# Six of sixteen low-part subtractions of h computed by GpSimd instead of VectorE in the opening stage of a hybrid decoder layer

## The chip, the cores and the metric

The kernel runs on all eight NeuronCores of one Trainium2 chip. Each core computes 128 of the 1024 output rows. The metric is the device time in microseconds of the slowest core; a program is over when its last core is. A core has five engines with queues of their own: TensorE (PE in the profile, PEld for its weight loads), VectorE (DVE), ScalarE (ACT), GpSimd (POOL) and SyncE (SP, which here only issues DMAs).

## What is computed

```
mod = silu(c) @ w_ada + b_ada ;  shift, scale, gate = split(mod)
h   = layernorm(x) * (1 + scale) + shift            # (1024, 2048)
proj = h @ w_in                                     # (2048 -> 7168)
rq, rk, rv, rg, hq, hf, hi, hg = split(proj)
ret = retention(rotary(rq), rotary(rk), rv) ; hgo = hgrn2(hq, hf, hi)
mixed = [rmsnorm(ret)*silu(rg) | rmsnorm(hgo)*norm_w*silu(hg)]
x   = layernorm(alpha*x + gate * (mixed @ w_out)) * ln_w + ln_b
```

Every large product is made in float32 accuracy from two parts per operand: a high part rounded to the matmul's type (fp32r) and a low part, the difference. A product is three matmuls: high*high, high*low, low*high. So each tile of h needs h_hi (a rounding copy) and h_lo (a subtraction) before TensorE can use it.

## The kernel before, in words

The whole of h, transposed, lies in SBUF as 16 k tiles of 128 partitions by 1024 columns: `h_hi[:, k, :]` and `h_lo[:, k, :]`. In a **first stage** each core normalises x and turns it (up to about 44 us), and then goes through k = 0 to 15, with everything spread over five engines whose order is written out by hand:

- SP issues the loads: 32 blocks of `w_mod`, 1 MB each, into seven buffers (four `ada_in` and, once they are free, three `x_in` tiles), two for each k, and between them the first weight tiles of `w_in`, 256 KB each, into a ring of eight slots. A load of a block waits until VectorE has used what lay in its buffer (`ada_used`).
- VectorE makes each block into one column of shift or scale (`mod_column`, L1548: a multiplication of two 128x2048 operands with a running sum). `mod_column(2k)` is the shift and `mod_column(2k+1)` the scale of tile k.
- ScalarE then makes the modulated tile (L1132) and its high part (L1134, `h_made`), and the high parts of the weights (L1124, `w_hi`).
- VectorE makes the low part of the tile, `low_h(k)` (L1578, `h_ready`), a 128x1024 subtraction of two SBUF operands; it stands one k later in VectorE's order: `mod_column(2k)`, `low_h(k-1)`, `mod_column(2k+1)`, and for even k one `w_lo` (L1569), the low part of a weight tile, behind these.
- GpSimd makes the low part of one weight tile for each pair of k (`pool_lo(("early", 0, kp))`, L2122, 128x512). That is all that it does in this part of the stage.
- TensorE waits for `h_ready` and works off tile k: 12 matmuls into `main` for the forget gate (`first_forget`, 512 columns each) and 21 of 256 columns into four other banks (`early_values`).

When tile 15 is done, TensorE goes on with the remaining column blocks of the projection, whose weights come through the same ring: a load waits for the matmuls that free its slot.

In the program's listing `tt` is a tensor_tensor instruction of the engine in whose block it stands.

Of the kernel before, what the change touches and what calls it, by code (L numbers as in the profile page):

```python
# [19 lines left out]
ALU = mybir.AluOpType  # L20
F32 = mybir.dt.float32
# [6 lines left out]
NT, NK = T // P, D // P  # L28
# [169 lines left out]
SPLIT_ORDER += [("out", 0, j) for j in range(OUT_LEAD, len(OUT_ORDER))]  # L198

LO_ON_POOL = 4  # L200
OWN_LO_ON_POOL = 3
LO_POOL_UNITS = []

SPLIT_NO, USED_NO, LO_NO = {}, {}, {}
for _step in SPLIT_ORDER:
    _kind, _u, _n = _step
    SPLIT_NO[_step] = len(SPLIT_NO) + 1
    _on_pool = (_kind == "early" or _kind == "out" and _n % LO_ON_POOL == LO_ON_POOL - 1
                or _kind == "own" and _u in LO_POOL_UNITS and _n % OWN_LO_ON_POOL == OWN_LO_ON_POOL - 1)
    _engine = "pool" if _on_pool else "dve"  # L210
# [90 lines left out]
def hymba_layer(nc, x, c, positions, core_tab, w_mod, w_gate, b_ada, w_in, lb_logits, hg_norm_w, w_out, ln_w, ln_b, out):  # L301
# [6 lines left out]
    def place(name, at, shape, dt=F32):  # L308
        size = (int(np.prod(shape[1:])) * (1 if dt == U8 else 4) + 31) // 32 * 32
        assert start + at + size <= nc.sbuf_usable_end, (name, start + at + size - nc.sbuf_usable_end)  # L310
        return nc.alloc_sbuf_tensor_at(name, list(shape), dt, offset=start + at), at + size
# [3 lines left out]
    h_hi, at = place("h_hi", 0, [P, NK, T], F32R)  # L315
    h_lo, at = place("h_lo", at, [P, NK, T], F32R)
# [3 lines left out]
    lnx_t = place("lnx_t", H_LO, [P, NK, T])[0]  # L320
# [151 lines left out]
    def sem(name):  # L472
        return ctx.enter_context(nc.semaphore(name))
# [10 lines left out]
    lb_ready, ln_ready = sem("lb_ready"), sem("ln_ready")  # L484
    cond_spread, cond_placed, ada_used, scale_bias = sem("cond_spread"), sem("cond_placed"), sem("ada_used"), sem("scale_bias")
    angle_ready, trig_ready = sem("angle_ready"), sem("trig_ready")
    h_made, h_ready = sem("h_made"), sem("h_ready")
    w_loaded = [sem(f"w_loaded{i}") for i in range(OUT_RING + XE_SLOTS)]
    w_hi_ready, w_used = sem("w_hi_ready"), sem("w_used")
    w_lo_ready = {"dve": sem("w_lo_ready"), "pool": sem("w_lo_ready_pool")}  # L490
# [30 lines left out]
    def ring_slot(step):  # L521

        if step[0] == "out":
            slot = OUT_SLOTS[step[2] % OUT_RING]
            earlier = OUT_FIRST // RING if slot < RING else int(slot < RING + STEPS - XE_SLOTS)
            return slot, 16 * (earlier + step[2] // OUT_RING + 1)
        if step[0] == "own" and step[1] == LAST_OWN:
            return (OUT_RING if step[2] < XE_SLOTS else RING - XE_SLOTS) + step[2], 16
        i = RING_NO[step]
        return i % RING, 16 * (i // RING + 1)  # L530
# [33 lines left out]
    def raw_of(step):  # L564
        if step[0] == "x":
            return x_raw[:, step[2] % XSLOTS, :]
        return slot_of(ring_slot(step)[0], w_raw, ew_raw, tw_raw, xw_raw, kx_raw, xe_raw)

    def low_of(step):
        if step[0] == "x":  # L570
            return x_low[:, step[2] % XSLOTS, :]
        return slot_of(ring_slot(step)[0], w_low, ew_low, tw_low, xw_low, kx_low, xe_low)

    def high_of(step):
        if step[0] == "x":
            return x_high[:, step[2] % XSLOTS, :]
        return slot_of(ring_slot(step)[0], w_high, ew_high, tw_high, xw_high, kx_high, xe_high)
# [9 lines left out]
    def wait_lo(engine, step):  # L587
        engine.wait_ge(w_lo_ready[LO_NO[step][0]], LO_NO[step][1])
# [126 lines left out]
    def _(pe):  # L715
        def mm(*a, **k):
            return nc.tensor.matmul(*a, skip_group_check=True, **k)  # L717
# [63 lines left out]
        def first_forget(k):  # L781

            step = ("all", 0, k // 2)
            slot, _ = ring_slot(step)
            wait_lo(pe, step)
            if k == 0:
                pe.wait_ge(x_placed, 4 * NT)
            pe.wait_ge(h_ready, k + 1)
            for b in range(4):
                at = (k % 2) * W + b // 2 * P  # L790
                for i, (wp, hp) in enumerate(PARTS):
                    last = mm(main[:, b, :], w_part[wp][:, slot, at:at + P], h_part[hp][:, k, b % 2 * 512:(b % 2 + 1) * 512],
                              start=(k == 0 and i == 0), stop=(k == NK - 1 and i == 2))
                if k == NK - 1:
                    last.then_inc(bank_done[b], 1)
            if k % 2 and k < NK - 1:
                last.then_inc(w_used, 1)
# [213 lines left out]
        for k in range(NK):  # L1011
            first_forget(k)
            early_values(k)
# [56 lines left out]
    def _(act):  # L1070
# [64 lines left out]
        for step in RING_STEPS[NK:START_SPLITS]:  # L1135
            w_hi(step)

        act.wait_ge(h_ready, NK)

        def make_trig():  # L1140
            act.wait_ge(angle_ready, 1)
# [365 lines left out]
    def _(dve):  # L1507
        tt, ts, stt = nc.vector.tensor_tensor, nc.vector.tensor_scalar, nc.vector.scalar_tensor_tensor
# [65 lines left out]
                    w_lo(step)  # L1574

        def low_h(k):
            dve.wait_ge(h_made, k + 1)
            tt(h_lo[:, k, :], lnx_t[:, k, :], h_hi[:, k, :].bitcast(F32), ALU.subtract).then_inc(h_ready, 1)  # L1578

        for k in range(NK):  # L1580
            mod_column(2 * k)
            if k:
                low_h(k - 1)
            mod_column(2 * k + 1)
            if k % 2 == 0:
                split_lo(RING_STEPS[k:k + 2])
        low_h(NK - 1)
        split_lo(RING_STEPS[NK:START_SPLITS])

        ts(minus_mean, x_mean, -1.0, None, ALU.mult)  # L1590
        tt(zeta_rstd, zeta, x_rstd_all[:, 0:NPRE].unsqueeze(2).broadcast_to([P, NPRE, RET_HEADS]),
           ALU.mult).then_inc(zeta_ready, 1)
        dve.wait_ge(h_ready, NK)

        def gate_add(i):

# [391 lines left out]
    def _(pool):  # L1988
        tt, gts = nc.gpsimd.tensor_tensor, nc.gpsimd.tensor_scalar
# [129 lines left out]
        def pool_lo(step):  # L2119

            pool.wait_ge(w_hi_ready, SPLIT_NO[step])
            tt(low_of(step), raw_of(step), high_of(step).bitcast(F32), ALU.subtract).then_inc(w_lo_ready["pool"], 1)  # L2122

        for kp in range(STEPS):
            pool_lo(("early", 0, kp))

        for u, (kind, i, _, _) in enumerate(UNIT):
            if u in LO_POOL_UNITS:
                for kp in range(OWN_LO_ON_POOL - 1, STEPS, OWN_LO_ON_POOL):
                    pool_lo(("own", u, kp))  # L2130
            if kind in ("hq", "hi"):
                decay_keys(i)
                level_products(i)
            elif (kind, i) == ("rk", 0):
                make_angles()
                load_decays()
            elif (kind, i) == ("rk", 1):
                rotate_keys(0)
                rotate_queries(0)
                weight_keys()  # L2140
                centre(0)
                centre(1)
            elif (kind, i) == ("rg", 2):
                rotate_keys(1)
                rotate_queries(1)
            elif kind == "g":
                for k in range(NK):
                    if k and k + 2 < NK:
                        centre(k + 2)
                    if k == 2:  # L2150
                        pool.wait_ge(own_done, OWN_NO[OWN_NAME["own", LAST_OWN]])
                        pool.dma_start(x_own[:], x_t[:, NPRE, :]).then_inc(late_in, 16)
                    for step in SPLITS_AT[u, k]:
                        if LO_NO[step][0] == "pool":
                            pool_lo(step)
# [34 lines left out]
```

## Time and profile before

| | us |
|---|---|
| median of 3 runs | 869.43 (866.99 to 870.19) |
| profiled execution, time | 875.86 |
| profiled execution, span of its slowest core (6) | 874.0 |
| spans of cores 0 to 7 in it | 868.7, 871.0, 869.8, 873.4, 867.0, 864.1, 874.0, 871.1 |
| TensorE busy on core 6 | 802.8 (92%) |
| VectorE busy on core 6 | 544.6 (62%) |
| GpSimd busy on core 6 | 193.6 (22%) |

The spans run from the first to the last instruction of a core. In a timeline a line gives the start, the duration, the engine, the program line, the operation and its operands, and in brackets the idle time of the engine ahead of it with what ended that. An instruction that is stalled after it has started shows the stall as a longer duration. Consecutive instructions of VectorE overlap by some 0.08 us in the records, so distances between starts are the better measure of what each costs.

### The profile page before, as it was taken

Reading aid. Unit: us, or ns where it says so; the run is one execution under the profiler, and the core shown is the slowest. Engines: PE = TensorE matmul, PEld = TensorE weight load, DVE = VectorE, ACT = ScalarE, POOL = GpSimd, SP = SyncE. Lnnn points to the kernel's source line nnn. Section 1 sums busy time; section 2 is a strip of 40 time slices with the busy share of each in tenths; the row PEclk is TensorE's granted clock in tenths of the full one; section 3 lists DMA queues with packets and bytes.
Section 4 is the critical chain, followed back from the end, with each engine's and each line's share of the span. In section 5 each row is a group of like instructions: output and inputs, shape, how many; then the busy total and the mean of one; then the engine's idle time right before and its main releaser. Section 6 shows DMA issues by size and latency. Waiting matters only on the chain.

```text
span 874.0 us, 13192 instructions; the slowest of 8 cores (864.1 to 874.0 us)
## 1 busy us (share of the span) xinstructions
PE 802.8 (92%) x5201; PEld 732.3 (84%) x5201; DVE 544.6 (62%) x821; ACT 393.7 (45%) x660; POOL 193.6 (22%) x207
## 2 busy tenths in 40 slices
PE   2659887799999999999999999999999999999993
PEld 2648776788899988899888999999999888888882
DVE  4599988548546744337442384455648658774878
ACT  3744353673156312462224623225356555553770
POOL 3510111006002400006000051364111523320340
PEclk9968999989999999999999999999999988999888
DMA  8999998555545546544434344454466554542992
GB/s 276 333 331 335 337 326 262 147 142 128 132 117 144 124 107 132 110 127 127 105 88 134 109 116 114 109 160 123 115 185 184 152 179 151 171 128 76 283 317 94
DMA packets 99949, 149.24 MB, mean 171 GB/s; under 512 B 7448, under 2 KB 73328, under 8 KB 94384
## 3 DMA queue, kind: packets, MB, share of 16 engines
q1 hardware_dynamic: 98944, 146.99, 58.8%
q0 software_dynamic: 224, 1.31, 0.5%
q8 instruction: 41, 0.67, 0.3%
q10 hardware_dynamic: 720, 0.10, 0.1%
q14 instruction: 20, 0.16, 0.1%
HBM read 147.33 MB, written 1.05 MB: 170 GB/s over the span
## 4 chain that ended last, share of the span: by engine, by line
PE 72%; DVE 11%; DMA 7%; issue 3%; ACT 3%; POOL 2%; DVEq 1%; ACTq 0%; POOLq 0%
PE main L717 48%; PE own L717 12%; PE sc L717 7%; DMA w_raw<-w_in 4%; DVE ada_in L1548 3%; PE aux L717 3%; DVE x_in L1548 2%; DMA x_in<-w_mod 2%; POOL x_in L2002 2%; DVE h_lo L1578 1%; DMA ada_in<-w_mod 1%; DVE w_low L1569 1%; ACT lnx_t L1132 1%; ACT h_hi L1134 1%; PE sc L939 1%
## 5 line engine op out<-in xcount | busy, mean ns | idle before, releaser
L1569 DVE TENSOR_TENSOR w_low<-w_raw,w_high 128x512 fp32r<-128x512 f32 x229 | 168.2, 761 | 167.6 <-ACT w_high L1124 167.2
L1124 ACT ACTIVATE w_high<-w_raw 128x512 fp32r<-128x512 f32 x242 | 148.8, 629 | 249.6 <-DMA w_raw<-w_in 246.9
L717 PE MATMUL main<-w_high,h_hi 128*128 128x256 f32 x640 | 183.1, 286 | 2.6 <-DVE w_low L1569 1.8
L717 PE MATMUL main<-w_high,h_lo 128*128 128x256 f32 x640 | 181.4, 283 | 0.0
L717 PE MATMUL main<-w_low,h_hi 128*128 128x256 f32 x640 | 181.4, 283 | 0.0
L717 PE MATMUL main<-h_hi,w_high 128*128 128x512 f32 x256 | 104.7, 409 | 27.1 <-DVE h_lo L1578 27.0
L717 PEld LDWEIGHTS main<-w_high,h_hi 128*128 128x128 f32 x640 | 123.2, 192 | 3.1 <-DVE w_low L1569 3.1
L717 PEld LDWEIGHTS main<-w_low,h_hi 128*128 128x128 f32 x640 | 123.2, 193 | 0.0
L717 PEld LDWEIGHTS main<-w_high,h_lo 128*128 128x128 f32 x640 | 123.2, 192 | 0.0
L717 PE MATMUL main<-h_hi,w_low 128*128 128x512 f32 x256 | 102.0, 398 | 0.0
L717 PE MATMUL main<-h_lo,w_high 128*128 128x512 f32 x256 | 102.0, 398 | 0.0
L717 PEld LDWEIGHTS main<-h_hi,w_high 128*128 128x128 f32 x256 | 49.8, 195 | 38.7 <-issue 29.6
L717 PE MATMUL own<-w_high,h_hi 128*128 128x256 f32 x240 | 69.4, 289 | 4.5 <-DVE w_low L1569 4.5
L2102 POOL COPY k_own<-g_k 128x128 f32<-128x128 f32 x8 | 4.4, 545 | 297.4 <-DVE g_s L1765 297.4
L717 PE MATMUL own<-w_high,h_lo 128*128 128x256 f32 x240 | 69.1, 288 | 0.0
L717 PE MATMUL own<-w_low,h_hi 128*128 128x256 f32 x240 | 69.0, 288 | 0.0
L717 PEld LDWEIGHTS main<-h_hi,w_low 128*128 128x128 f32 x256 | 49.4, 193 | 10.9
L717 PEld LDWEIGHTS main<-h_lo,w_high 128*128 128x128 f32 x256 | 49.8, 194 | 9.1
L1606 DVE SCALAR_TENSOR_TENSOR gate_acc<-w_raw,vecs,gate_acc 128x512 f32<-128x512 f32 x60 | 54.3, 905 | 1.4 <-DMA w_raw<-w_gate 0.3
L717 PEld LDWEIGHTS own<-w_high,h_hi 128*128 128x128 f32 x240 | 47.0, 196 | 7.0 <-DVE w_low L1569 5.4
L1548 DVE CUSTOM_DVE_ANT_0 ada_in<-ada_in,cond_bc,smalls_t 128x2048 f32<-128x2048 f32 x21 | 51.1, 2442 | 2.5 <-DMA ada_in<-w_mod 2.5
L717 PEld LDWEIGHTS own<-w_low,h_hi 128*128 128x128 f32 x240 | 47.2, 196 | 1.6
(339 smaller groups left out, 1618.9 us busy)
## 6 DMA issues: line engine op xcount, KB each, us to landing
w_raw<-w_in SPq DMA_DIRECT2D x224, 256.0 KB, 4.4
ada_in<-w_mod SPq DMA_DIRECT2D x21, 1024.0 KB, 18.8
w_raw<-w_gate SPq DMA_DIRECT2D x64, 256.0 KB, 4.5
x_in<-w_mod SPq DMA_DIRECT2D x11, 1024.0 KB, 16.9
ew_raw<-w_out SPq DMA_DIRECT2D x33, 256.0 KB, 7.9
x_in<-x SPq DMA_DIRECT2D x8, 1024.0 KB, 17.9
x_raw<-x SPq DMA_DIRECT2D x16, 448.0 KB, 3.9
w_raw<-w_out SPq DMA_DIRECT2D x18, 256.0 KB, 9.4
```

The source lines that it names most:

```text
L717: return nc.tensor.matmul(*a, skip_group_check=True, **k)
L939: last = nc.tensor.transpose(bank[:, i * P:(i + 1) * P], k_dec_of(n)[:, part // 2, t * P:(t + 1) * P], ident[:])
L1124: fn(high_of(step), raw_of(step), ACT.Copy).then_inc(w_hi_ready, 1)
L1132: fn(lnx_t[:, k, :], lnx_t[:, k, :], ACT.Identity, bias=shift_t[:, k:k + 1], scale=scale1_t[:, k:k + 1])
L1134: fn(h_hi[:, k, :], lnx_t[:, k, :], ACT.Copy).then_inc(h_made, 1)
L1548: nc.vector.tensor_tensor_reduce(out=block, in0=block, in1=cond_bc[:], scale=1.0, scalar=ada_bias[:, n % 2 * NK + k:n % 2 * NK + k + 1], o ...
L1569: tt(low_of(step), raw_of(step), high_of(step).bitcast(F32), ALU.subtract).then_inc(w_lo_ready["dve"], 1)
L1578: tt(h_lo[:, k, :], lnx_t[:, k, :], h_hi[:, k, :].bitcast(F32), ALU.subtract).then_inc(h_ready, 1)
L1606: stt(out=gate_acc[:], in0=w_raw[:, slot, :], scalar=cond[:, k:k + 1], in1=gate_acc[:], op0=ALU.mult, op1=ALU.add).then_inc(gate_used, 1)
L2002: gts(x_in[t][:], x_in[t][:], rstd_t, offset, ALU.mult, ALU.add).then_inc(x_normed, 1)
L2102: nc.gpsimd.tensor_copy(k_own[:, cc * P:(cc + 1) * P], g_k[:, cc, OWN])
```

## The change

For k = 1, 3, 5, 7, 9 and 11 VectorE leaves out `low_h(k)`. GpSimd makes the same subtraction behind its weight tile of the same pair, after a wait for `h_made`, and counts it in a semaphore of its own, `h_ready_pool`. TensorE's wait for `h_ready` counts only VectorE's tiles, and for the six tiles it waits for `h_ready_pool` too. The two later waits for `h_ready` of ScalarE and VectorE count ten tiles instead of sixteen. No operand, buffer, matmul or DMA is changed.

```diff
+LOW_H_POOL = 12
@@ TensorE, first_forget(k)
-            pe.wait_ge(h_ready, k + 1)
+            pe.wait_ge(h_ready, k + 1 - min(k + 1, LOW_H_POOL) // 2)
+            if k % 2 and k < LOW_H_POOL:
+                pe.wait_ge(h_ready_pool, k // 2 + 1)
@@ ScalarE and VectorE, behind the stage
-        act.wait_ge(h_ready, NK)
+        act.wait_ge(h_ready, NK - LOW_H_POOL // 2)
-        dve.wait_ge(h_ready, NK)
+        dve.wait_ge(h_ready, NK - LOW_H_POOL // 2)
@@ VectorE, low_h(k)
+            if k % 2 and k < LOW_H_POOL:
+                return
             dve.wait_ge(h_made, k + 1)
             tt(h_lo[:, k, :], lnx_t[:, k, :], h_hi[:, k, :].bitcast(F32), ALU.subtract).then_inc(h_ready, 1)
@@ GpSimd
         for kp in range(STEPS):
             pool_lo(("early", 0, kp))
+            k = 2 * kp + 1
+            if k < LOW_H_POOL:
+                pool.wait_ge(h_made, k + 1)
+                tt(h_lo[:, k, :], lnx_t[:, k, :], h_hi[:, k, :].bitcast(F32), ALU.subtract).then_inc(h_ready_pool, 1)
```

## Rows read from the trace of the kernel before

**Rows 1.** Spans of the cores: core, span, mean granted TensorE clock.

```profile
core 3: 873.4 us, clock 0.944
...
core 6: 874.0 us, clock 0.960
```

**Rows 2.** Busy time by stretch on core 3, columns as in its first line.

```profile
core 3: us, PE busy (x) PEld busy (x) DVE busy (x) ACT busy (x) POOL busy (x), PEclk, DMA share, GB/s
...
100.00:120.00 20.00, 17.85 (x108) 15.70 (x108) 19.65 (x17) 8.80 (x11) 2.56 (x2) 0.96 1.00 320
120.00:140.00 20.00, 16.44 (x91) 14.28 (x90) 19.83 (x18) 8.43 (x9) 1.28 (x1) 0.86 0.99 334
140.00:148.00 8.00, 8.00 (x50) 7.17 (x49) 7.83 (x7) 4.94 (x6) 3.37 (x1) 0.95 0.88 289
```

**Rows 3.** Timeline of VectorE on core 3, one pair of k.

```profile
97.00 2.34 DVE L1548 CUSTOM_DVE_ANT_0 ada_in<-ada_in,cond_bc,smalls_t 128x2048 f32<-128x2048 f32 x1
...
99.27 2.34 DVE L1548 CUSTOM_DVE_ANT_0 ada_in<-ada_in,cond_bc,smalls_t 128x2048 f32<-128x2048 f32 x1
...
101.79 1.23 DVE L1578 TENSOR_TENSOR h_lo<-lnx_t,h_hi 128x1024 fp32r<-128x1024 f32 x1 [0.17 <-ACT h_hi L1134]
102.93 3.37 DVE L1548 CUSTOM_DVE_ANT_0 ada_in<-ada_in,cond_bc,smalls_t 128x2048 f32<-128x2048 f32 x1
...
106.23 0.68 DVE L1569 TENSOR_TENSOR w_low<-w_raw,w_high 128x512 fp32r<-128x512 f32 x1
106.84 2.34 DVE L1548 CUSTOM_DVE_ANT_0 x_in<-x_in,cond_bc,smalls_t 128x2048 f32<-128x2048 f32 x1
```

**Rows 4.** Timelines of GpSimd on core 3, two of its eight weight tiles.

```profile
102.88 1.28 POOL L2122 TENSOR_TENSOR w_low<-w_raw,w_high 128x512 fp32r<-128x512 f32 x1 [11.98 <-ACT w_high L1124]
...
142.82 3.37 POOL L2122 TENSOR_TENSOR w_low<-w_raw,w_high 128x512 fp32r<-128x512 f32 x1 [12.15 <-ACT w_high L1124]
```

**Rows 5.** Timeline of VectorE on core 3 beside the second of these.

```profile
142.69 2.35 DVE L1548 CUSTOM_DVE_ANT_0 ada_in<-ada_in,cond_bc,smalls_t 128x2048 f32<-128x2048 f32 x1
...
144.96 1.78 DVE L1569 TENSOR_TENSOR w_low<-w_raw,w_high 128x512 fp32r<-128x512 f32 x1
```

**Rows 6.** Timeline of GpSimd on core 3, a multiplication of 895 columns after the stage.

```profile
197.31 2.12 POOL L2104 TENSOR_TENSOR k_dec_first<-g_k,g_s 128x895 f32<-128x895 f32 x1
```

**Rows 7.** Timeline of VectorE on core 3, one operation beside it and its like alone.

```profile
197.29 2.69 DVE L1606 SCALAR_TENSOR_TENSOR gate_acc<-w_raw,vecs,gate_acc 128x512 f32<-128x512 f32 x1
...
206.55 0.75 DVE L1606 SCALAR_TENSOR_TENSOR gate_acc<-w_raw,vecs,gate_acc 128x512 f32<-128x512 f32 x1
```

**Rows 8.** Timeline of ScalarE on core 3: the tile of k = 7.

```profile
100.70 1.06 ACT L1134 ACTIVATE h_hi<-lnx_t 128x1024 fp32r<-128x1024 f32 x1
```

**Rows 9.** Groups of instructions on core 6 up to 230 us, with idle time ahead.

```profile
L1548 DVE CUSTOM_DVE_ANT_0 ada_in<-ada_in,cond_bc,smalls_t 128x2048 f32<-128x2048 f32 x21 | 51.1, 2442 | 2.5 <-DMA ada_in<-w_mod 2.5
...
L1548 DVE CUSTOM_DVE_ANT_0 x_in<-x_in,cond_bc,smalls_t 128x2048 f32<-128x2048 f32 x11 | 27.7, 2534 | 1.6 <-DMA x_in<-w_mod 1.6
```

**Rows 10.** Timeline of VectorE on core 6, the last block.

```profile
149.13 2.35 DVE L1548 CUSTOM_DVE_ANT_0 ada_in<-ada_in,cond_bc,smalls_t 128x2048 f32<-128x2048 f32 x1 [0.45 <-DMA ada_in<-w_mod]
```

**Rows 11.** Busy time by stretch on core 6, columns as in rows 2.

```profile
120.00:140.00 20.00, 15.65 (x94) 13.83 (x95) 17.69 (x15) 8.21 (x8) 1.76 (x1) 1.00 1.01 335
140.00:148.00 8.00, 6.33 (x41) 5.47 (x39) 8.00 (x9) 3.58 (x4) 2.19 (x1) 1.00 0.91 304
```

**Rows 12.** Timeline of TensorE on core 3, the first matmuls of k = 8 and 9.

```profile
110.47 0.52 PE L717 MATMUL main<-h_hi,w_high 128*128 128x512 f32 x1 [1.69 <-DVE h_lo L1578]
...
116.41 0.47 PE L717 MATMUL main<-h_hi,w_high 128*128 128x512 f32 x1 [0.24 <-DVE h_lo L1578]
```

**Rows 13.** Chain that ended last, core 3, end of the stage: start, us, what.

```profile
152.45 1.25 ACT lnx_t L1132
...
154.86 1.24 DVE h_lo L1578
...
156.23 2.99 PE main L717 x12
159.22 0.71 PE own L717 x6
159.93 1.44 PE sc L717 x12
161.37 0.36 PE aux L717 x3
161.73 4.65 PE own L717 x36
166.40 6.86 DMA w_raw<-w_in
```

More of the change, by code:

```diff
@@ L486, in hymba_layer @@
     angle_ready, trig_ready = sem("angle_ready"), sem("trig_ready")
-    h_made, h_ready = sem("h_made"), sem("h_ready")
+    h_made, h_ready, h_ready_pool = sem("h_made"), sem("h_ready"), sem("h_ready_pool")
     w_loaded = [sem(f"w_loaded{i}") for i in range(OUT_RING + XE_SLOTS)]
```

## The prediction

> **What bounds the kernel now.** I read the spans of the cores first, then the stage by stretches of time, then the order of VectorE's instructions in it, and last the chain of waits at its end. Two cores end within 0.6 us of each other, core 6 at 874.0 and core 3 at 873.4 [rows 1], so a change must be followed on both. In the first stage on core 3 VectorE is busy 19.65 and 19.83 of 20 us, and the DMA engines at a share of 1.00 and 0.99 [rows 2]: two resources are full at once. Which of them sets the pace shows in VectorE's idle time. On cores 0 to 5 no `mod_column` between 44 and 150 us carries a wait for a DMA, so VectorE is the bound there, with a period of 13.26 us for two tiles of h. On core 6, which starts these blocks 3 us earlier than core 3, VectorE waits 2.5 + 1.6 = 4.1 us for its 32 blocks [rows 9], the last 0.45 us of it ahead of the very last one [rows 10]; core 7 waits once, 0.23 us. So core 6 has some cover, the others have none. TensorE is no bound in the stage: its work on one k tile takes 2.99 + 0.71 + 1.44 + 0.36 = 5.50 us [rows 13], 11.0 for two, and it waits for h_lo ahead of a tile [rows 12]. At the stage's end the last block, ScalarE's two passes, the last h_lo and the matmuls of tile 15 follow each other without a gap, and what follows is fed by loads that wait for matmuls to free ring slots [rows 13]. A shift of the stage's end is passed on whole; I found no later wait that would take it up.
>
> **What is removed from VectorE.** `low_h` of an odd tile stands between `mod_column(2k+2)` and `mod_column(2k+3)`. Two blocks with nothing between them start 99.27 - 97.00 = 2.27 us apart; with the odd low_h between them it is 102.93 - 99.27 = 3.66 us [rows 3]. So leaving it out saves 1.39 us: 1.14 of work and 0.25 of waiting for ScalarE's h_hi. Six tiles: 8.3 us.
>
> **What is added.** GpSimd gets six subtractions of 128x1024, and is otherwise nearly idle (2.56 us of 20) [rows 2]. Its own time is no matter; what matters is what VectorE does meanwhile. When a weight tile of GpSimd starts at 102.88 [rows 4], just ahead of VectorE's block at 102.93, that block takes 3.37 us instead of 2.34 [rows 3]: 1.03 us longer, beside a GpSimd operation of 1.28. When GpSimd comes second, at 142.82, behind VectorE's block of 142.69, it takes 3.37 us [rows 4]: it stands until the block ends near 145.0, runs, and now VectorE's next operation, a 128x512 subtraction, takes 1.78 us instead of 0.68 [rows 3, 5]: 1.10 us longer. All eight weight tiles show one or the other or fall on an idle VectorE. The two engines don't work side by side on such operands; they take turns, whole instructions at a time.
>
> That is also the rule in the Trainium skill, "SBUF — State Buffer", section "Who interferes with whom": a VectorE instruction with two SBUF inputs and a GpSimd instruction that reads SBUF exclude each other for the whole instruction. By that rule, the trace agrees, moving work between these two engines unloads nothing and costs VectorE the longer of the two durations.
>
> The moved tile is twice as large as the weight tile. The nearest row is a GpSimd operation of 895 columns: 2.12 us [rows 6], beside which a VectorE operation takes 2.69 instead of 0.75 us [rows 7], 1.94 longer. From 512 to 895 columns that is 0.84 to 0.91 us more, 2.2 to 2.4 ns a column, so 1024 columns hold VectorE for 1.94 + 0.28 = 2.2 us (2.4 if the whole of GpSimd's duration counts). I take 2.2.
>
> The Trainium skill, "GPSIMD Engine Reference", section "3.1 Elementwise", gives a two-input operation of 2048 columns as 4497 ns on GpSimd; half of that is 2.25 us, an estimate, and would leave the sum as it is.
>
> **Where the stall falls.** h_made of an odd tile comes at 100.70 + 1.06 = 101.76 [rows 8], 2.49 us behind the start of the shift block of the next tile (99.27) [rows 3]. In the new order the next block starts already at +2.27, just ahead of that. GpSimd comes second, stands until +4.54, works until about +6.75, and w_lo and the blocks behind it wait. The weight tile of GpSimd, which had stalled VectorE from +3.6 on, now stands behind the wait for h_made in GpSimd's queue and behind the 2.2 us; its own stall of 1.1 us comes later but is no larger. Nothing waits for it in a hurry: TensorE needs it only behind `first_forget` of the even tile, whose h_lo comes at about +11.9.
>
> **The sum on VectorE:** per tile 2.2 - 1.39 = +0.8 us, a period of 14.1 instead of 13.26, and for six tiles +4.9 us. On cores 0 to 5 that is the shift of the stage's end; on core 7 about +4.7. On core 6 the waits of 4.1 us take it up as long as the landing times stay: +0.8. They stay if the DMA queue never runs dry; at 14.1 us a pair VectorE frees 4.5 MB each, 335 GB/s, just what the DMA engines have delivered (335 GB/s) [rows 11], so a load that is issued late still finds a queue ahead of it.
>
> **What TensorE sees.** The even h_lo comes about 11.9 us into a pair and the odd one 6.75 into the next, so the two waits of 1.69 and 0.24 us [rows 12] become one of some 3 us ahead of the odd tile. 11.0 us of work still fit into 14.1. Behind it all matmuls of the tile are queued, and the even tile follows it 0.4 us late. From k = 12 on the order is the old one, tiles come every 6.6 us on average, and the delay of tile 11 is gone by tile 14. The added waits themselves cost nothing beside this. The final waits of ScalarE and VectorE for h_ready end with tile 15, as before. SP's order isn't touched.
>
> **The time.** Core 3 becomes the last: 873.4 + 4.9 = 878.3 against a span of 874.0, core 6 ends at 874.8. That is +4.3 us in this execution, 875.86 to 880.2, which is 6.4 above the median of the runs. Which core ends last varies; if it is one of those without cover in both kernels, the whole +4.9 shows. I take +4.6: 869.4 + 4.6 = **874.0 us**, 0.53% slower. With 2.4 us a tile it would be 6 x 1.0 = +6.1, 875.5; with 2.0, +3.7, 873.1.
>
> **The rivals.**
> - *The loads are the real bound, and VectorE's extra time hides under them.* It holds for core 6 today. For it: both resources stand at a share of 1.00 on all cores, and one execution alone shows cores 0 to 5 without waits. Against it: those six cores show not one. It would give what core 6 gets, +0.8: 870.2 us, not slower.
> - *The moved work does unload VectorE*: the port is given up between, or GpSimd mostly finds VectorE idle. It decides from the point where a moved tile stalls VectorE by less than 1.39 us. Then up to 8.3 us leave VectorE, but the loads allow almost none of it: on core 6 the DMA share stays 1.01 and then 0.91 [rows 11], so the last block could come 0.7 us earlier, on core 3 1.0 us (0.12 of 8 us) [rows 2]. About 868.5 us, never 8 us faster. Against it stand the rows of both kinds of stall.
> - *TensorE's clock gives way in the longer pauses.* On core 3 the granted clock is 0.86 between 120 and 140 [rows 2], and core 6 has 1.00 there [rows 11]; 5.5 us of work become 6.4 at 0.86, and with a lower level ahead of each odd tile two tiles could reach the 14.1 us. That would add some 2 us at the end: 876 us.
> - *That the change doesn't do what it says* I leave out: the counts of both semaphores follow from the list of tiles.
>
> **How the numbers follow.** VectorE pays as summed: 0.58, of which 0.42 above 873.8, because the sum lies 0.3 us above that line with an uncertainty of 1.3 from the price and from which core is last. Covered by loads: 0.22. TensorE's clock on top: 0.10. Unloaded: 0.10, of which 0.04 beyond -0.5%. A measurement of this kernel tells about 0.5% (4.3 us) from no change. Slower by more: 0.42 + 0.10 = 0.52; within: 0.16 + 0.22 + 0.06 = 0.44; faster: 0.04. The range of the likeliest case is 872.5 to 875.7; the one asked for reaches down to the unloaded and covered cases and up to the clock's: 868.3 to 877.3.
>
> **What would show it.** In the profile after: L2122's neighbour, a GpSimd subtraction of 128x1024, six times, 2.4 us where it has VectorE's pause and over 4 us where it came second; `w_low` L1569 or a block L1548 longer by 2.2 us beside each; VectorE's period at 14.1 us on core 3; the last block of L1548 starting near 155.0 on core 3 and near 150 on core 6; fewer DMA waits on core 6. Wrong: a period below 13.3 us, or the last block at the old time on cores 0 to 5, with DMA waits in VectorE's idle time that weren't there before.

## The result and the profile after

| | before | after |
|---|---|---|
| median, us (6 runs each) | 869.81 (866.99 to 871.7) | 874.32 (873.37 to 875.55) |
| ratio | | 1.0053, 95% interval 1.0037 to 1.0070 |
| profiled execution, time | 875.86 | 875.55 |
| its slowest core, span | core 6, 874.0 | core 2, 873.8 |

The change costs 4.5 us (3.2 to 6.1 by the interval). Executions in which the cores of one die ran longer at a lower clock than the others are left out of every ratio. The two profiled executions have nearly the same time, because the one of before was 6.4 us above its median; so the cost has to be read inside the stage. Lines have moved: L1548, L1569, L1578 and L717 are now L1551, L1572, L1583 and L718; GpSimd's weight tile is L2127 and its new subtraction L2134.

VectorE on core 2, a timeline of one pair of k, beside [rows 3]:

```profile
100.33 2.34 DVE L1551 CUSTOM_DVE_ANT_0 ada_in<-ada_in,cond_bc,smalls_t 128x2048 f32<-128x2048 f32 x1
...
102.60 2.34 DVE L1551 CUSTOM_DVE_ANT_0 ada_in<-ada_in,cond_bc,smalls_t 128x2048 f32<-128x2048 f32 x1
...
104.88 2.83 DVE L1572 TENSOR_TENSOR w_low<-w_raw,w_high 128x512 fp32r<-128x512 f32 x1
107.63 3.36 DVE L1551 CUSTOM_DVE_ANT_0 x_in<-x_in,cond_bc,smalls_t 128x2048 f32<-128x2048 f32 x1
...
110.93 1.22 DVE L1583 TENSOR_TENSOR h_lo<-lnx_t,h_hi 128x1024 fp32r<-128x1024 f32 x1
...
118.88 2.87 DVE L1572 TENSOR_TENSOR w_low<-w_raw,w_high 128x512 fp32r<-128x512 f32 x1
121.67 3.36 DVE L1551 CUSTOM_DVE_ANT_0 ada_in<-ada_in,cond_bc,smalls_t 128x2048 f32<-128x2048 f32 x1
```

GpSimd on core 2 at the same time, beside [rows 4]:

```profile
102.90 4.26 POOL L2134 TENSOR_TENSOR h_lo<-lnx_t,h_hi 128x1024 fp32r<-128x1024 f32 x1 [8.06 <-ACT h_hi L1137]
107.13 1.72 POOL L2127 TENSOR_TENSOR w_low<-w_raw,w_high 128x512 fp32r<-128x512 f32 x1
```

The two blocks at 100.33 and 102.60 now follow each other with no `low_h` between them: 1.39 us are saved. GpSimd's subtraction starts at 102.90, 0.30 us behind VectorE's block of 102.60. It stands until the block ends and then works, 4.26 us in all. VectorE's `w_low` of 104.88 takes 2.83 us where [rows 3] have 0.68: **2.15 us** of stall. Right behind it GpSimd's weight tile stalls the block of 107.63 by 1.02 us, as before. From 107.63 to 121.67 a pair takes 14.04 us; before, it was 116.18 - 102.93 = 13.25 us on core 3. All six moved tiles look so: 4.26 to 4.30 us on GpSimd.

The groups of VectorE's blocks on core 6 up to 230 us, beside [rows 9]: the idle time behind the second bar, 2.5 and 1.6 us before, is gone.

```profile
L1551 DVE CUSTOM_DVE_ANT_0 ada_in<-ada_in,cond_bc,smalls_t 128x2048 f32<-128x2048 f32 x21 | 53.8, 2584 | 0.0
...
L1551 DVE CUSTOM_DVE_ANT_0 x_in<-x_in,cond_bc,smalls_t 128x2048 f32<-128x2048 f32 x11 | 28.6, 2622 | 0.0
```

The best measure of the stage is the distance between the starts of the first and the last of the 32 blocks, taken from each core's timeline of VectorE, since a core may start some 4 us earlier or later. "Own" is this distance less VectorE's waits for DMAs. On core 3 these two blocks are, before and after:

```profile
47.65 2.35 DVE L1548 CUSTOM_DVE_ANT_0 ada_in<-ada_in,cond_bc,smalls_t 128x2048 f32<-128x2048 f32 x1
...
150.07 2.34 DVE L1548 CUSTOM_DVE_ANT_0 ada_in<-ada_in,cond_bc,smalls_t 128x2048 f32<-128x2048 f32 x1
```

```profile
46.42 2.35 DVE L1551 CUSTOM_DVE_ANT_0 ada_in<-ada_in,cond_bc,smalls_t 128x2048 f32<-128x2048 f32 x1
...
153.42 2.34 DVE L1551 CUSTOM_DVE_ANT_0 ada_in<-ada_in,cond_bc,smalls_t 128x2048 f32<-128x2048 f32 x1
```

All cores:

| us | before | after |
|---|---|---|
| distance, cores 0 to 5 | 102.42 to 102.71 | 106.88 to 107.00 |
| distance, core 7 | 102.75 (wait 0.23) | 106.96 |
| distance, core 6 | 104.50 (waits 4.15, own 100.35) | 106.97 |
| waits for DMAs, any core | cores 6 and 7 only | none |
| last h_lo to the last matmul of tile 15 | 5.62 to 5.67, core 4 6.53 | 5.62 to 7.63 |

Seven cores lose 4.2 to 4.6 us before the last block, core 6 loses 2.5. The 4.5 us of the distance agree with the 4.5 us of the median.

Busy time by stretch on core 3, columns as in [rows 2]:

```profile
100.00:120.00 20.00, 16.90 (x92) 14.95 (x92) 20.00 (x17) 9.96 (x11) 9.02 (x3) 0.80 1.01 334
120.00:140.00 20.00, 17.26 (x85) 14.91 (x84) 20.00 (x14) 6.98 (x8) 8.89 (x4) 0.78 0.98 316
```

VectorE is "busy" for 20.00 of 20 us with fewer instructions than before (17 and 14 against 17 and 18), and GpSimd for 9 us instead of 2.56 and 1.28. Stalled time counts as busy: the row looks like two engines sharing the work, while each has the other's time in it.

TensorE on core 2, the first matmul of two odd tiles, and the chain that ended last there, beside [rows 12] and [rows 13]:

```profile
79.23 0.52 PE L718 MATMUL main<-h_hi,w_high 128*128 128x512 f32 x1 [3.05 <-POOL h_lo L2134]
...
93.28 0.47 PE L718 MATMUL main<-h_hi,w_high 128*128 128x512 f32 x1 [0.94 <-POOL h_lo L2134]
```

```profile
130.94 4.28 POOL h_lo L2134
...
135.35 4.58 PE main L718 x12
...
142.44 2.75 PE main L718 x12
...
147.70 3.11 PE main L718 x12
...
153.61 3.39 PE main L718 x12
...
159.81 3.15 PE main L718 x12
...
165.51 4.33 PE own L718 x36
```

The chain runs through GpSimd's last moved tile (k = 11) and then through TensorE alone: from 135.35 to the end of the stage it has no gap on this core. It reaches tile 15 0.4 us behind that tile's h_lo (ready at 159.39), where a TensorE that waits for it starts 0.14 us behind. The first twelve matmuls take 2.75 us in tile 12 and 4.58 in tile 11. Busy time by stretch on core 2, columns as in [rows 2], shows the clock there, with 1.84 us of waiting just ahead:

```profile
135.30:138.00 2.70, 2.65 (x7) 2.13 (x8) 2.70 (x2) 0.10 (x1) 1.59 (x1) 0.51 1.03 320
```

The granted clock was 0.51 behind that pause, the lower of its two levels (1.2 and 2.4 GHz), and 0.82 and 0.81 in tiles 13 and 14, which took 5.91 and 6.20 us. Whether this is a second cost of the change is taken up in experiment 7.

### The profile page after: what moved, and what is told of

It is laid out like the page before. It is cut to its first block, busy times and chain, and to the rows that moved or that the text cites. A ratio compares the mean times of both kernels' runs of the same rounds, so it can differ in the third digit from the quotient of the medians.

```text
span 873.8 us, 13192 instructions; the slowest of 8 cores (866.1 to 873.8 us)
## 1 busy us (share of the span) xinstructions
PE 808.2 (92%) x5201; PEld 737.8 (84%) x5201; DVE 554.1 (63%) x815; ACT 393.3 (45%) x660; POOL 220.9 (25%) x213
## 4 chain that ended last, share of the span: by engine, by line
PE 77%; DVE 13%; issue 3%; POOL 2%; ACT 2%; DMA 1%; ACTq 0%; DVEq 0%; POOLq 0%
PE main L718 52%; PE own L718 12%; PE sc L718 8%; DVE ada_in L1551 4%; PE aux L718 3%; DVE x_in L1551 3%; DVE w_low L1572 2%; POOL x_in L2007 2%; DMA w_raw<-w_in 1%; DVE h_lo L1583 1%; PE sc L942 1%; POOL h_lo L2134 0%; DVE g_s L1770 0%; DVE z L1988 0%; DVE gate_acc L1611 0%
## 5 line engine op out<-in xcount | busy, mean ns | idle before, releaser
L1572 DVE TENSOR_TENSOR w_low<-w_raw,w_high 128x512 fp32r<-128x512 f32 x229 | 180.2, 816 | 162.1 <-ACT w_high L1127 161.7
L718 PE MATMUL main<-w_high,h_hi 128*128 128x256 f32 x640 | 182.8, 286 | 0.8 <-DVE w_low L1572 0.8
L718 PE MATMUL main<-w_high,h_lo 128*128 128x256 f32 x640 | 181.1, 283 | 0.0
L718 PE MATMUL main<-w_low,h_hi 128*128 128x256 f32 x640 | 181.1, 283 | 0.0
L718 PE MATMUL main<-h_hi,w_high 128*128 128x512 f32 x256 | 107.0, 418 | 23.4 <-DVE h_lo L1583 11.9
L718 PEld LDWEIGHTS main<-w_high,h_hi 128*128 128x128 f32 x640 | 122.8, 192 | 1.2 <-DVE w_low L1572 1.2
L718 PEld LDWEIGHTS main<-w_low,h_hi 128*128 128x128 f32 x640 | 122.8, 192 | 0.0
L718 PEld LDWEIGHTS main<-w_high,h_lo 128*128 128x128 f32 x640 | 122.7, 192 | 0.0
L718 PE MATMUL main<-h_lo,w_high 128*128 128x512 f32 x256 | 104.5, 408 | 0.0
L718 PE MATMUL main<-h_hi,w_low 128*128 128x512 f32 x256 | 104.3, 408 | 0.0
L718 PEld LDWEIGHTS main<-h_hi,w_high 128*128 128x128 f32 x256 | 51.1, 200 | 34.3 <-issue 24.8
L718 PE MATMUL own<-w_high,h_hi 128*128 128x256 f32 x240 | 69.7, 290 | 5.2 <-DVE w_low L1572 5.2
L718 PE MATMUL own<-w_low,h_hi 128*128 128x256 f32 x240 | 69.3, 289 | 0.0
L718 PE MATMUL own<-w_high,h_lo 128*128 128x256 f32 x240 | 69.2, 288 | 0.0
L718 PEld LDWEIGHTS main<-h_hi,w_low 128*128 128x128 f32 x256 | 51.2, 200 | 11.4
L718 PEld LDWEIGHTS main<-h_lo,w_high 128*128 128x128 f32 x256 | 51.5, 201 | 9.4
L718 PEld LDWEIGHTS own<-w_high,h_hi 128*128 128x128 f32 x240 | 47.4, 197 | 7.9 <-DVE w_low L1572 6.1
L1551 DVE CUSTOM_DVE_ANT_0 ada_in<-ada_in,cond_bc,smalls_t 128x2048 f32<-128x2048 f32 x21 | 53.8, 2586 | 0.0
L1135 ACT ACTIVATE lnx_t<-lnx_t,vecs 128x1024 f32<-128x1024 f32 x16 | 19.9, 1244 | 65.2 <-DVE vecs L1551 65.2
```

The lines of the kernel that those rows point to most:

```text
L1135: fn(lnx_t[:, k, :], lnx_t[:, k, :], ACT.Identity, bias=shift_t[:, k:k + 1], scale=scale1_t[:, k:k + 1])
L1551: nc.vector.tensor_tensor_reduce(out=block, in0=block, in1=cond_bc[:], scale=1.0, scalar=ada_bias[:, n % 2 * NK + k:n % 2 * NK + k + 1], o ...
```

## The experiments

My theory, as in the prediction: GpSimd's subtraction holds VectorE for its own duration (2.15 us), VectorE is the bound, and the stage's end shifts by 6 x (2.15 - 1.39). The rivals: GpSimd's instruction costs VectorE nothing and something else is late; the loads set the pace; TensorE pays for odd tiles that come late. The mean granted TensorE clock wasn't the same on all pairs of cores here (0.98, or 0.95 and less), which moves a span more than the effects sought. So beside the ratio stands, as "cores", the mean span of those cores that were granted at least 0.97, with its standard error, first for the kernel and then for the kernel before in the same batch.

Diffs are cut to the lines that matter. Not shown: the scratch tile and, where GpSimd writes it, a wait of TensorE at tile 15 for the six results; and in experiments 1 and 7 a later copy of each core's own columns of the low part, which VectorE there makes in seven instructions instead of three, with the six tiles taken from `lnx_t`.

**1. Nobody makes the six low parts.** VectorE leaves them out, GpSimd doesn't take them.

```diff
@@ against the kernel after
-        h_part = (h_hi, h_lo)
+        h_part = (h_hi, h_hi)
-                pe.wait_ge(h_ready_pool, k // 2 + 1)
+                pe.wait_ge(h_made, k + 1)
@@ GpSimd
-            k = 2 * kp + 1
-            if k < LOW_H_POOL:
-                pool.wait_ge(h_made, k + 1)
-                tt(h_lo[:, k, :], lnx_t[:, k, :], h_hi[:, k, :].bitcast(F32), ALU.subtract).then_inc(h_ready_pool, 1)
```

> The low parts of the six odd tiles are made by nobody: VectorE leaves them out as in the changed kernel, and GpSimd doesn't make them either. TensorE waits for h_made of those tiles, and all its matmuls read the high part of h where they read the low part before, so their number and size stay; the product of the low part is missing from the result. This shows what the removal alone gives, and whether the loads allow it. Measure: the distance from the start of VectorE's first block of w_mod to the start of its last, 102.45 us before on cores without DMA waits, 106.95 after. My theory (VectorE's stall behind GpSimd is the whole loss, the loads are just behind VectorE): VectorE's own sum falls by 6 x 1.39 = 8.3 us to 94.1, but the loads stop it near 101 to 102, with some 7 us of new DMA waits; time about 1 us below before, 868 to 869. If the loads had room: distance 94.1, no DMA waits, time 861.5. If what costs is TensorE getting odd tiles late and not VectorE: time as before, as they come early here.

Ratio 0.9969 (0.993 to 1.0008); cores 862.73 ± 0.33 against 863.07 ± 0.21: no difference, where 1 us less was expected. VectorE's own time fell to 90.7 to 93.4 us, some 10 us less than before and more than the 8.3 expected, since GpSimd's stalls now fall in part inside waits. The distance is 100.9 to 105.1 us, because waits for DMAs of 9.4 to 12.5 us came in; on seven of eight cores it is even longer than before. Its groups on core 3 up to 230 us show them, nearly all with a DMA as the releaser:

```profile
L1551 DVE CUSTOM_DVE_ANT_0 ada_in<-ada_in,cond_bc,smalls_t 128x2048 f32<-128x2048 f32 x21 | 50.1, 2394 | 5.3 <-DMA ada_in<-w_mod 5.2
L1551 DVE CUSTOM_DVE_ANT_0 x_in<-x_in,cond_bc,smalls_t 128x2048 f32<-128x2048 f32 x11 | 25.6, 2345 | 6.4 <-DMA x_in<-w_mod 6.2
```

So the kernel before stood on two bounds at nearly the same height: VectorE at 102.45 us and the loads at a mean of 103.4. Taking work from VectorE alone brought nothing; giving it work shows in the distance at once (experiments 3 and 6).

**2. GpSimd fills the six tiles with zeros** in place of the subtraction: the same order, waits and semaphores, an instruction that reads nothing. The low part of these tiles is missing from the product.

```diff
-                tt(h_lo[:, k, :], lnx_t[:, k, :], h_hi[:, k, :].bitcast(F32), ALU.subtract).then_inc(h_ready_pool, 1)
+                nc.gpsimd.memset(h_lo[:, k, :].bitcast(F32), 0.0).then_inc(h_ready_pool, 1)
```

> As the changed kernel, but GpSimd writes zeros into the six odd low tiles (memset, 128x1024, no SBUF input) in place of the subtraction: the low part of these tiles is missing from the result. Same waits, same order, same semaphores; only the reading is gone. My theory, the port: an operation that reads nothing stalls nobody, VectorE behaves as with the tiles left out, distance 101 to 102 with DMA waits, time 868 to 869. Rival (any GpSimd instruction, or the hand-over through its queue, costs): with a memset of about 1 us the stall is 1 us a tile, distance 102.45 - 8.3 + 6 = 100 on VectorE's sum alone and w_low L1572 1 us longer than 0.68; if the cost sits in the waits and the late tiles, the time stays at 874.

Ratio 0.9987 (0.9945 to 1.0028); cores 862.42 ± 0.40 against 863.07 ± 0.21; own 89.9 to 92.8, waits for DMAs 9.4 to 14.8. The timeline of both engines on core 3:

```profile
60.54 2.34 DVE L1551 CUSTOM_DVE_ANT_0 x_in<-x_in,cond_bc,smalls_t 128x2048 f32<-128x2048 f32 x1
60.81 0.95 POOL L2134 MEMSET h_lo<- 128x1024 f32 x1 [10.91 <-ACT h_hi L1137]
61.87 2.16 POOL L2127 TENSOR_TENSOR w_low<-w_raw,w_high 128x512 fp32r<-128x512 f32 x1
62.82 0.08 DVE L1551 DVE_READ_ACCUMULATOR2_ANT vecs<- 128x1 f32 x1
62.82 1.77 DVE L1572 TENSOR_TENSOR w_low<-w_raw,w_high 128x512 fp32r<-128x512 f32 x1
```

The fill of the same 128x1024 tile takes 0.95 us in the middle of VectorE's block, and the block keeps its 2.34. The 1.77 us of `w_low` is GpSimd's weight tile, which has now moved ahead of it. VectorE's own time is no longer than in experiment 1, so the order of the queues and the new semaphore cost it nothing; the 2.15 us belong to GpSimd's reading instruction.

**3. The stall by itself.** The kernel before, with VectorE's sixteen subtractions all left in place, and an extra subtraction on GpSimd into a scratch tile for the six odd tiles.

```diff
@@ GpSimd, behind pool_lo(("early", 0, kp)), against the kernel before
+            k = 2 * kp + 1
+            if k < 12:
+                pool.wait_ge(h_made, k + 1)
+                if k > 1:
+                    pool.wait_ge(h_ready_pool, k // 2)
+                tt(scratch[:], h_hi[:, k, :].bitcast(F32), h_hi[:, k, :].bitcast(F32), ALU.subtract).then_inc(h_ready_pool, 1)
```

> The disputed cost by itself: the kernel before, with VectorE making all sixteen low tiles, and GpSimd in addition makes a subtraction of 128x1024 (the high part from itself) into a buffer that nobody reads, six times, at the places of the change. TensorE gets every tile from VectorE. My theory: VectorE pays 2.15 us for each and saves nothing: distance 102.45 + 12.9 = 115.4, time 869.8 + 12.9 = 882.7. Rival (VectorE isn't hurt by GpSimd, what costs is that TensorE's odd tiles come late): distance and time as before, 869.8.

Ratio 1.0143 (1.0082 to 1.0204); cores 871.33 ± 0.53 against 863.07 ± 0.21, +8.3 us. The distance is 112.52 to 112.56 on all eight cores, 10.1 more than before, or 1.7 a tile: less than the 2.15 expected. The time shows 8.3 of these 10.1; where the other 1.8 went, no run shows. The extra instruction reads one tile twice; the subtraction of the change reads two. So I let it read two:

```diff
-                tt(scratch[:], h_hi[:, k, :].bitcast(F32), h_hi[:, k, :].bitcast(F32), ALU.subtract).then_inc(h_ready_pool, 1)
+                tt(scratch[:], h_hi[:, k - 1, :].bitcast(F32), h_hi[:, k, :].bitcast(F32), ALU.subtract).then_inc(h_ready_pool, 1)
```

> As the run with the extra subtraction, whose operand was one tensor read twice and which stalled VectorE by only 1.71 us (period 14.96 instead of 13.26), but now its two operands are the high parts of two tiles (k-1 and k). If the shorter stall came from reading one tensor twice, the period becomes 13.26 + 2.15 = 15.4 us and the distance 102.45 + 12.9 = 115.4. If it came from GpSimd starting together with VectorE's low_h instead of behind a block, both stay at 14.96 and 112.5.

The distance is 115.36 to 115.58: 102.45 + 6 x 2.15 = 115.35. The time of its one execution was 886.13, with half of the cores at a clock of 0.95; three cores at 0.97 and more have 876.20 ± 1.85 against 861.03 ± 0.22. The timelines of core 2, first with one tile, then with two:

```profile
106.56 2.93 POOL L2135 TENSOR_TENSOR scratch<-h_hi 128x1024 f32<-128x1024 f32 x1 [8.71 <-ACT h_hi L1138]
107.66 3.98 DVE L1552 CUSTOM_DVE_ANT_0 ada_in<-ada_in,cond_bc,smalls_t 128x2048 f32<-128x2048 f32 x1
```

```profile
106.76 3.44 POOL L2135 TENSOR_TENSOR scratch<-h_hi 128x1024 f32<-128x1024 f32 x1 [8.71 <-ACT h_hi L1138]
107.86 4.49 DVE L1552 CUSTOM_DVE_ANT_0 ada_in<-ada_in,cond_bc,smalls_t 128x2048 f32<-128x2048 f32 x1
```

VectorE's block, 2.34 us alone, becomes 3.98 and 4.49: stalls of 1.64 and 2.15 us. Nothing of VectorE's work was moved here, so the price of the moved tile is shown on its own.

**4. One input.** GpSimd copies h_hi into h_lo in place of the subtraction, so the low part is not the true one.

```diff
-                tt(h_lo[:, k, :], lnx_t[:, k, :], h_hi[:, k, :].bitcast(F32), ALU.subtract).then_inc(h_ready_pool, 1)
+                nc.gpsimd.tensor_copy(h_lo[:, k, :], h_hi[:, k, :].bitcast(F32)).then_inc(h_ready_pool, 1)
```

> As the changed kernel, but GpSimd copies the high part into the low tile (128x1024, one SBUF input) in place of the subtraction: the low part of the six tiles is wrong. Between the subtraction (two inputs, 2.15 us of stall) and the memset (none). My theory (the stall is the time GpSimd reads SBUF): the copy takes about 1 us and stalls VectorE for 0.9 to 1.1 us a tile; VectorE's own time (distance less DMA waits) 102.45 - 8.3 + 6 x 1.0 = 100.1. Rival (only a second input makes the two engines collide): no stall, own time at or under 94.

One execution: 865.94 us, cores 861.49 ± 0.94 against 860.69 ± 0.24; own 96.1 to 98.9 (100.1 was expected), waits for DMAs 1.9 to 8.7. Timeline of both engines on core 3:

```profile
84.81 2.96 POOL L2134 CAST h_lo<-h_hi 128x1024 fp32r<-128x1024 f32 x1 [8.04 <-ACT h_hi L1137]
86.80 0.08 DVE L1551 DVE_READ_ACCUMULATOR2_ANT vecs<- 128x1 f32 x1
86.80 1.52 DVE L1572 TENSOR_TENSOR w_low<-w_raw,w_high 128x512 fp32r<-128x512 f32 x1
...
110.22 1.04 POOL L2134 CAST h_lo<-h_hi 128x1024 fp32r<-128x1024 f32 x1 [8.04 <-ACT h_hi L1137]
```

The copy takes 1.04 us where it comes first and 2.96 where it comes behind VectorE's block, whose neighbour `w_low` then takes 1.52 instead of 0.68: a stall of 0.84 us, just under the 0.9 to 1.1 expected. A stall under 1.39 us was the condition of the prediction's rival "the moved work does unload VectorE". Here it is met, VectorE's own time falls, and as that rival said, no time comes of it: the loads take it.

**5. The other direction.** The kernel before, with GpSimd's eight weight tiles given to VectorE, so that GpSimd does nothing beside it. Run in two batches.

```diff
@@ against the kernel before
-    _on_pool = (_kind == "early" or _kind == "out" and _n % LO_ON_POOL == LO_ON_POOL - 1
+    _on_pool = (_kind == "out" and _n % LO_ON_POOL == LO_ON_POOL - 1
-        for kp in range(STEPS):
-            pool_lo(("early", 0, kp))
```

> The opposite of the change, from the kernel before: GpSimd does nothing in the loop, and VectorE makes the eight low parts of the early weight tiles too (128x512, 0.61 us each by the distance of starts). My theory: each GpSimd tile of 128x512 stalls VectorE by 1.03 to 1.10 us, so VectorE gains 8 x (1.06 - 0.61) = 3.6 us: distance 98.9, of which the loads leave 1 to 3 us; time 867 to 869, faster than before by 0 to 0.3%. The rival (work on GpSimd relieves VectorE, and the loss of the change has another cause): distance 102.45 + 4.9 = 107.3, time 874.

> GpSimd's eight weight tiles made by VectorE once more, for the time. The first look had VectorE's own work down by 3.6 us (distance less DMA waits 98.9 instead of 102.45) and all of it turned into DMA waits of 2.8 to 5.6 us. My theory: loads and VectorE are level in the kernel before, so the time is that of before within 0.3%: ratio 0.998 to 1.002. Rival (GpSimd's help was worth its stalls): ratio 1.004.

Ratios 1.0037 (0.9997 to 1.0077) and 1.0021 (0.9989 to 1.0054); cores 862.75 ± 0.35 against 863.07 ± 0.21 and 861.14 ± 0.33 against 861.03 ± 0.22: no difference. The ratios alone don't tell "as before" (0.998 to 1.002) from the rival's 1.004; the cores do, with differences of -0.3 ± 0.4 and +0.1 ± 0.4 us where 1.004 would be +3.5. VectorE's own time fell to 98.8 to 99.1 us in the second batch, so it does eight more instructions in 3.4 us less, and DMA waits of 3.0 to 6.2 us took the room. Timeline and groups of core 3 in the second batch:

```profile
62.88 1.29 DVE L1569 TENSOR_TENSOR w_low<-w_raw,w_high 128x512 fp32r<-128x512 f32 x2
```

```profile
L1548 DVE CUSTOM_DVE_ANT_0 ada_in<-ada_in,cond_bc,smalls_t 128x2048 f32<-128x2048 f32 x21 | 49.1, 2349 | 3.5 <-DMA ada_in<-w_mod 3.4
L1548 DVE CUSTOM_DVE_ANT_0 x_in<-x_in,cond_bc,smalls_t 128x2048 f32<-128x2048 f32 x11 | 25.7, 2348 | 1.4 <-DMA x_in<-w_mod 1.4
```

Two `w_low` on VectorE together take 1.29 us; one on VectorE and one on GpSimd took 0.68 + 1.03.

**6. Three tiles instead of six**, in two batches.

```diff
-LOW_H_POOL = 12
+LOW_H_POOL = 6
```

> The change with three tiles (k = 1, 3, 5) instead of six. My theory: VectorE's distance grows by 3 x 0.75 = 2.25 us to 104.7, less what DMA waits on a core cover; TensorE has caught up long before the stage ends, last matmul 5.6 to 5.7 us behind the last low part; time +2.2 us, ratio 1.0025. Rival (TensorE's late tiles at the stage's end are the cost): distance alike, but the ratio is 1.000.

> Three moved tiles again, for the time: the first run had the distance as summed (104.65, +2.2) but a ratio of 1.0095, at a lower granted clock than the runs of before beside it. My theory (VectorE's +2.2 us is the cost, the rest was the clock of those executions): ratio 1.0025, about half of the changed kernel's. Rival (moving any tile costs TensorE's clock something later): ratio 1.008 or more, with the granted clock under that of before on all cores.

The distance is 104.60 to 104.69 us in both, half of the way (102.45, 104.65, 106.95). In time the size is poorly resolved: ratios 1.0095 (1.0057 to 1.0132) and 0.9979 (0.9922 to 1.0036), which contradict each other. The clocks differ: in the first batch 32 of 56 cores had 0.97 or more against 130 of 160 of the kernel before, in the second 56 of 96 against 124 of 232, so in the second a low clock wasn't more frequent with the moved tiles. By the cores it is 862.16 ± 0.45 against 861.03 ± 0.22 and 862.74 ± 0.38 against 860.69 ± 0.24, so +1.1 and +2.05 where +2.2 was expected.

**7. Are late odd tiles a cost of their own?** GpSimd subtracts as in the change, but into a scratch tile, and TensorE doesn't wait for it. All matmuls read h_hi in place of h_lo.

```diff
@@ against the kernel after
-        h_part = (h_hi, h_lo)
+        h_part = (h_hi, h_hi)
-                pe.wait_ge(h_ready_pool, k // 2 + 1)
+                pe.wait_ge(h_made, k + 1)
@@ GpSimd
-                tt(h_lo[:, k, :], lnx_t[:, k, :], h_hi[:, k, :].bitcast(F32), ALU.subtract).then_inc(h_ready_pool, 1)
+                tt(scratch[:], lnx_t[:, k, :], h_hi[:, k, :].bitcast(F32), ALU.subtract).then_inc(h_ready_pool, 1)
```

> The changed kernel with TensorE's lateness taken away: GpSimd makes the six subtractions at the same places and with the same operands as in the change, but writes them into a buffer that nobody reads, and TensorE waits for h_made of the odd tiles instead of GpSimd's result; all matmuls read the high part of h where they read the low part, so the low part's product is missing from the result. VectorE's loss stays, TensorE's late odd tiles are gone. My theory (VectorE's stall is the cost, TensorE's lateness adds 0.3 to 1.8 us at the end of the stage on some cores of the changed kernel): distance of VectorE's blocks 107.0 as in the changed kernel, last matmul of the stage 5.6 to 5.7 us behind the last low part of h, time 0.3 to 1 us under the changed kernel's ratio: 1.0045. Rival (the late odd tiles and TensorE's clock are the cost): ratio 1.000 to 1.001.

> GpSimd's results unread and TensorE not late, again, for the time: the first run had distance 107.1, as the changed kernel, the last matmul 6.36 us behind the last low part on six of eight cores (so TensorE's lag there has another cause than the late tiles), and a ratio of 1.0126 at granted clocks of 0.95. My theory: the ratio of the changed kernel, 1.0045 to 1.005, or less by up to 0.001. Rival (the late odd tiles are the cost of the change): 1.000 to 1.001.

The change itself was run again beside the second:

> The changed kernel again, as the yardstick for the two runs beside it, since these chips' TensorE clock varies between executions. Expected: distance 106.95 on every core, no DMA waits, ratio 1.005 (1.003 to 1.008), and on cores with equal granted clock 4 to 5 us more than before.

The first batch didn't decide (ratio 1.0126, 1.0093 to 1.0159; only four cores at the higher clock, 863.95 ± 1.27 against 861.03 ± 0.22). In the second, ratios are 1.0007 (0.9959 to 1.0055) for the unread tiles and 1.0016 (0.9959 to 1.0072) for the change, the latter below the 1.003 to 1.008 expected; the cores are 865.01 ± 0.38 and 865.17 ± 0.34, against 860.69 ± 0.24 for the kernel before: +4.3 and +4.5 us. With TensorE free of the wait for the moved tiles the whole cost is still there; the difference between the two is 0.2 ± 0.5 us. The distances are 107.1 to 107.3 us for the unread tiles and 106.92 to 107.03 for the change, and neither has a wait for a DMA on any core.

So the odd tiles' lateness is no cost. The pauses themselves are not taken away by this: TensorE now waits as long ahead of the even tile. Core 1, the change run again, and then the second run of the unread tiles:

```profile
108.26 0.47 PE L718 MATMUL main<-h_hi,w_high 128*128 128x512 f32 x1 [3.27 <-POOL h_lo L2134]
```

```profile
112.52 0.70 PE L720 MATMUL main<-h_hi,w_high 128*128 128x512 f32 x2 [3.30 <-DVE h_lo L1587]
```

What the pauses do shows when tiles are counted: of tiles 1 to 15 of all cores, 120 in a profile, some take 6.8 to 8.5 us instead of about 5.5, always behind a pause. There are 11 in the profile before, 26 after, 22 when the change was run again and 22 in the second run of the unread tiles. But experiments 1 and 2 have 19 each, with pauses of up to 4.5 us, and the time of the kernel before. Nor does a longer time from the last h_lo to the last matmul need tiles that come late from GpSimd: it is 7.5 and 7.7 us on two cores in experiment 2, and 6.4 on six of eight in the first run of the unread tiles, where 5.6 to 5.7 was expected.

## Why the prediction was right, and where its steps were not

The time was forecast at 874.0 us and measured at 874.32, +4.6 against +4.5. The mechanism held; that the numbers are this near is in part luck. The sum of +4.9 was 0.4 too large, and +4.6 lies between it and a +4.3 that rests in part on core 6 being covered, a step that failed.

- **VectorE sets the pace, without cover on seven cores.** Right: the 4.5 us of distance appear in the time (after, and +4.5 between cores in the repetition), and experiment 3 passes most of an added stall on too (+8.3 of 10.1). What the trace of before couldn't say is how close the other bound was. In experiments 1, 2, 4 and 5, where the loads decide, the distance is 103.2 to 103.5 us in the mean of the cores and 100.7 to 105.8 on single ones.
- **1.39 us removed a tile.** Right: the two blocks now start 102.60 - 100.33 = 2.27 us apart.
- **2.2 us added.** Measured 2.15, so +0.76 a tile by the two durations, and +0.75 by the distance, for +4.5 us instead of +4.9. The extrapolation from 895 columns held. The rule of the Trainium skill, "SBUF — State Buffer", "Who interferes with whom", that the two instructions exclude each other for their whole duration, agrees with the order of events in every row shown, also for the block with a running sum: GpSimd's 4.26 us are the rest of VectorE's block and its own time.
- **Core 6: +0.8 us, its waits take the rest up.** This step failed. Its distance grew by 2.47, and in the repetition core 6, which started first of all (44.39), also stood at 106.97 with no wait. The waits of 4.15 us were no cover of 4.15: the core's own time was 100.35, 2.1 less than elsewhere. Its stalls beside GpSimd add up to 6.5 us against 8.4 to 8.5 on the other cores, its waits for ScalarE to 0.9 against 1.2: they had fallen in part inside the waits for DMAs, where they cost nothing, and came out as soon as the waits went. The true cover is the distance of that core less the distance of the cores without waits, 104.50 - 102.45 = 2.05 us. It didn't matter for the time, since another core became the last.
- **One pause of some 3 us ahead of the odd tile, tile 11 late, made up by tile 14.** The pause is there, up to 3.3 us, and less where an earlier tile had run slowly. The catching up is wrong on core 2, whose TensorE ran without a gap from tile 11 to the end of the stage. The step took TensorE's work as 5.50 us a tile; tiles 11 to 14 took 7.09, 5.26, 5.91 and 6.20 there, at a granted clock of 0.51 behind the pause and of 0.82 and 0.81 in the last two. From the last h_lo to the last matmul it took 6.35 us in the mean of the cores after, 5.76 before, 5.86 in the repetition. So the mechanism of the rival of the clock is in the traces, and the change doubles the slow tiles (11 to 26 and 22). A cost of them isn't: it would be 0.6 us in one profile, 0.1 in the other, and experiments 1 and 2 have nearly as many at the time of before.
- **The last block near 155.0 on core 3, near 150 on core 6.** Measured 153.42 and 154.11. On core 3 it is the start: 46.42 instead of 47.65, so that a place on the clock says less than a distance. On core 6, 2.5 of the 4.2 us are a later start (47.14 instead of 44.63), and 1.7 are the failed step: the distance grew by 2.47 instead of 0.8.
- **The rivals.** Loads as the cover: wrong for this change, though they are a bound; they don't hide VectorE's extra time because VectorE was already as slow as they are. Unloading VectorE: it holds for a copy (0.84 us) and a fill (0), and brings nothing there.

No version was clearly faster than the kernel before, also of those that leave work out: less work on VectorE meets the loads, and fewer bytes were not tried.

## What to carry to other kernels

Before moving work from VectorE to an idle GpSimd, find one GpSimd instruction of the same kind in the trace beside VectorE and read what VectorE's neighbour gained in duration: for a subtraction of two tensors this was more than what VectorE saves (2.15 us against 1.39), so the move made the busier engine slower. Look also for the second bound: VectorE full and the DMA share at 1.00 at once means that relief may give nothing, as here, while added work shows at once. And a core's waits for DMAs are not cover in full; compare whole distances with a core that has none.

## What was not expected of the hardware

The stall of VectorE depends on what GpSimd's instruction reads. For 128x1024 it was 2.15 us with two different tiles and 1.64 with one tile read twice, which wasn't expected; GpSimd's instruction itself was as much shorter (2.93 us instead of 3.44 in the same place). A copy with one input stalled VectorE by 0.84 us and a fill not at all, both near what was expected. In the other order, a VectorE instruction already under way keeps its time and GpSimd's stands until it ends (4.26 and 2.96 us).
